# Products of the identity with itself ahead of TensorE's waits

## The chip, the cores and the metric

The kernel runs on one core of one Trainium2 chip. A core has TensorE (PE, matmuls; its weight loads are shown as PEld), VectorE (DVE), ScalarE (ACT), GpSimd (POOL) and SyncE (SP, which issues the DMAs). The metric is the device time of one execution in microseconds.

## The reference

The reference runs two small networks one after the other, all in float32, with batch 1, width 1024 and 512 latent tokens.

The first network has two layers over 512 latent and 256 context tokens. Scale, shift and gate vectors of each layer come from `silu(c) @ ada_w + ada_b`. Layer 0 joins differential attention (4 heads) with a bidirectional gated delta rule in chunks; layer 1 is neighbourhood attention with 8 heads of 128:

```python
for l in range(DEPTH):
    h = rms_norm(x, norm_mix[l]) * (1.0 + sc_m) + sh_m
    o, oc = even_mixer(...) if l % 2 == 0 else odd_mixer(...)
    x = x + g_m * o
    hf = rms_norm(x, norm_ffn[l]) * (1.0 + sc_f) + sh_f
    x = x + g_f * swiglu(hf, ffn_w_in[l], ffn_w_out[l])
```

The second network puts 16 meta tokens ahead of the 512 and has two layers, each with forgetting attention (8 heads of 64) beside chunked retention (4 heads of 128), an output projection and a gated feed-forward. A last rmsnorm gives the result. None of this is changed.

## The kernel before

Activations stand transposed in SBUF, `x[p, k, t]` with 8 slices k of 128 features. A float32 product is made of three fp32r products: an operand is split in a high and a low part, and `w_hi*act_hi + w_hi*act_lo + w_lo*act_hi` is summed in PSUM (eight banks, `ps[:, bank, 0:512]`). All weights pass through a ring of two slots (j = 0, 1): SP loads `raw`, ACT makes `w_hi` (L315, `hi_ready`), POOL makes `w_lo` (L368, `lo_ready`), PE multiplies and tells `block_done`, upon which ACT splits the next tile of that slot.

Each engine walks the same list of stages (`walk`) in its own program, and semaphores alone order them; inside an engine the program order holds. The stages: load, first norm, `front` (56 items, two for each weight block, that make the inputs of layer 0's mixer, with attention units behind items 31 and up), `gates_tab`, `delta`, `post`, then norms (`norm_rows`), `gate_up`/`down` feed-forward halves, `near` (layer 1's mixer), `project` (an output projection), and for each layer of the second network `second` (56 items again), projection and feed-forward, at last `final`.

What the change touches, with the lines of the kernel before:

- `pe_project` (L399) and `pe_gate_up` (L417): both wait for `lo_ready` and for the PSUM tiles (`tile_read`) or `gate_ready`, and then run `pe_products_fresh` (L394), which waits for `parts_ready` for each k. The ordinary turns behind them are L380. `project` has a fresh part three times: in layer 1 (with 7 of 8 slices begun) and in each layer of the second network (none begun).
- `pe_norm_rows`: sums of squares (L573, L576, `norm_sums`), then the scales spread over all partitions (L580, behind `norm_scale`). It runs seven times, with 6, 4 or 5 chunks of 128 tokens.
- `pe_front`: `item(at)` are the products L1050; `event` are small products and transposes (L1092, L1098, L1103) behind `front_square` and, before that, `front_post_read`; `turn(u)` (L1113) transposes the attention weights of unit u, `scores(u)` is L1123 to L1128, `weigh(u)` is L1135. In item at (u = at - 31) PE does turn(u-1), scores(u), weigh(u-1). DVE, in the same item, does `shift(u)`, `combine(u)` (ends with L1403, `diff_p`) and then `take(u-1)` (L1408, `diff_taken`). `turn(u)` waits for `diff_p` u+1, `diff_copied` u and `diff_taken` u, so for combine(u) and take(u-1).
- `end_phase` (L259) drains PE, ACT and DVE and lets each go on when all three have drained. It stands ahead of `gates_tab` (L839) and ahead of `delta`. In `gates_tab` ACT runs four silu (L826) and then reads L839's result (L828); at the start of `delta` POOL makes a table (L1818) that PE's L1455 needs.
- `pe_delta` has chunk steps `st` of `decay` (L1455), `turn_first` (L1474) and `level` (L1534, L1546, L1552). `pe_post` mixes `sums` (L1631), `spread(e)` (L1640) and `products(k)` (L1621).
- `near`: `turn(u)` is L1949 behind `near_p` and `near_copied`. `second`: `item` is L2235, `event` L2270 to L2287, `chunk_raw` L2296 and L2298, `turn(u)` L2327 behind `fox_p` and `fox_copied`, `weigh` L2367. An event waits for `post_read` of the event before it.

Of the kernel before, what the change touches and what calls it, by code (L numbers as in the profile page):

```python
# [20 lines left out]
P = 128  # L21
# [3 lines left out]
T = CTX + LAT  # L25
# [117 lines left out]
def build(nc, dram, out):  # L143
    with ExitStack() as ctx:
# [225 lines left out]


        def pe_products(pe, j, hi, lo, halves, kt, last=None):

            for k in range(kt):
                if k == kt - 1 and last is not None:
                    pe.wait_ge(s["tile_read"], last)
                w = slice(k * P, (k + 1) * P)
                for wt, acts in ((w_hi, hi), (w_hi, lo), (w_lo, hi)):
                    for b, (c0, cn) in enumerate(halves):
                        mm = pe.matmul(ps[:, 2 * j + b, 0:cn], wt[:, j, w], acts[:, k, c0:c0 + cn],  # L380
                                       start=(k == 0 and wt is w_hi and acts is hi), stop=(k == kt - 1 and wt is w_lo))
            mm.then_inc(s["block_done"], 1)
# [16 lines left out]
        def pe_project(pe, n, acts, halves, turns):  # L399
# [10 lines left out]
            if fresh is not None:  # L410
                pe.wait_ge(s["lo_ready"], b0 + SLOTS)
                pe.wait_ge(s["tile_read"], read0 + SLOTS)
                pe_products_fresh(pe, halves, fresh, n.pop("begun"))
            with pe.Fori(1, turns) as i:
                turn(i)

        def pe_gate_up(pe, n, halves, ada=None):  # L417
# [16 lines left out]
            for a, b, group in stretches(11, ada):  # L434
                if a == 0 and fresh is not None:
                    pe.wait_ge(s["lo_ready"], b0 + SLOTS)
                    pe.wait_ge(s["gate_ready"], g0 + 1)
                    pe_products_fresh(pe, halves, fresh)
                    a = 1
                if a < b:  # L440
                    if ada is not None and group is not None:
                        pe.wait_ge(s["ada_blank"], 2)
                    each(pe, a, b, lambda i: turn(i, group))
# [125 lines left out]
        def pe_norm_rows(pe, n, halves):  # L569
            chunks = norm_chunks(halves)  # L570
            pe.wait_ge(s["squares_added"], n.at("squares_added") + KD - 1)
            for i, (c, _) in enumerate(chunks):
                pe.matmul(ps[:, 7, 2 * i:2 * i + 2], nscr[:, 3, c:c + P], ones[:, 0:2], start=True, stop=True)  # L573
            pe.wait_ge(s["squares_ready"], n.at("squares_ready") + KD)
            for i, (c, _) in enumerate(chunks):
                mm = pe.matmul(ps[:, 7, 16 + 2 * i:18 + 2 * i], nscr[:, 1, c:c + P], ones[:, 0:2], start=True, stop=True)  # L576
            mm.then_inc(s["norm_sums"], 1)
            pe.wait_ge(s["norm_scale"], n.at("norm_scale") + 1)
            for i, (c, cn) in enumerate(chunks):
                mm = pe.matmul(norm_row[:, P * i:P * i + cn], norm_scales[:, 2 * i:2 * i + 1].to_broadcast([P, P]), ident[:, P - cn:P],  # L580
                               start=True, stop=True)
            mm.then_inc(s["norm_rows"], 1)

        def act_norm_rows(act, n, halves):
# [247 lines left out]

        def pe_gates_tab(pe, n):
            pe.wait_ge(s["tables_landed"], 32)
            pe.wait_ge(s["step_dve"], 2)
# [206 lines left out]
        def pe_front(pe, n):  # L1042
            fresh = n.pop("fresh")

            def products(at, k):
# [6 lines left out]
                if k == KD - 1:  # L1052
                    mm.then_inc(s["front_done"], 1)

            def item(at):
                if at % 2 == 0:
                    pe.wait_ge(s["lo_ready"], at // 2 + 1)
# [4 lines left out]
                elif at == 0:  # L1062
                    for k in range(KD):
                        pe.wait_ge(s["parts_ready"], fresh + k + 1)
                        products(0, k)
                        products(1, k)
# [16 lines left out]

            def event(kind, i):
                ev = front_no[kind, i]
                if ev:
                    pe.wait_ge(s["front_post_read"], ev)
                if kind == "turn":
                    h = i % 2
# [15 lines left out]

            def turn(u):
                _, _, nk = diff_unit(u)
                pe.wait_ge(s["diff_p"], u + 1)
                if u:
                    pe.wait_ge(s["diff_copied"], u)  # L1110
                    pe.wait_ge(s["diff_taken"], u)
                for t in range(nk // P):
                    mm = pe.transpose(ps[:, 5 + t // 4, (t % 4) * P:(t % 4 + 1) * P], dz[:, u % 2, 0, t * P:(t + 1) * P], ident)  # L1113
                mm.then_inc(s["diff_turned"], 1)
# [24 lines left out]
            for at in range(ITEMSF):  # L1139
# [9 lines left out]
                if front_event(at):  # L1149
                    event(*front_event(at))  # L1150
                if at >= 31:
                    u = at - 31
                    if u:
                        turn(u - 1)
                    if u < UNITSF:
# [291 lines left out]
        def pe_delta(pe, n):  # L1447
            inc = lambda mm: mm.then_inc(s["step_pe"], 1)

            def decay(st):  # L1450
                after(pe, "pool", st, "lam")
                if st:
# [16 lines left out]

            def turn_first(st):  # L1470
                after(pe, "dve", st, "lab")
                for d, e in EIGHT:
# [63 lines left out]

            def level(st, l):
                after(pe, "pool", st, f"b{l}")
                if l == 1:
# [72 lines left out]
        def pe_post(pe, n):  # L1612
# [13 lines left out]
            def sums():  # L1626
# [5 lines left out]
                mm.then_inc(s["post_sums"], 1)  # L1632

            def spread(e):
                pe.wait_ge(s["post_scale"], 1)
# [15 lines left out]
            spread(0)  # L1651
            spread(1)
            products(4)
            spread(2)
            products(5)
            spread(3)
            products(6)
            products(7)

        def act_post(act, n):  # L1660
# [220 lines left out]
        def pe_near(pe, n):  # L1881
# [61 lines left out]

            def turn(u):
                pe.wait_ge(s["near_p"], u + 1)
                if u >= 1:
                    pe.wait_ge(s["near_copied"], u)
                for t in range(6):
                    mm = pe.transpose(ps[:, 4 + t // 4, (t % 4) * P:(t % 4 + 1) * P], near_z[:, u % 2, t * P:(t + 1) * P], ident)  # L1949
# [23 lines left out]

            def step(u):
                if u:
                    turn(u - 1)
                if u < UNITS:
# [15 lines left out]
            for u in range(28, UNITS + 1):  # L1993
                step(u)
                for k in NEAR_PARTS.get(u - 1, ()):
# [231 lines left out]
        def pe_second(pe, n, l):  # L2227
# [34 lines left out]

            def event(kind, i):
                ev = event_no[kind, i]
                if ev:
                    pe.wait_ge(s["post_read"], ev0 + ev)
                if kind == "decay":
                    pe.wait_ge(s["f_cum"], l + 1)
# [46 lines left out]

            def turn(u):
                j, i = second_unit(u)
                pe.wait_ge(s["fox_p"], u0 + u + 1)
                if u0 + u >= 1:
                    pe.wait_ge(s["fox_copied"], u0 + u)  # L2320
                if j is None:
                    for t, (c0, rows) in enumerate(CHUNK):
# [48 lines left out]
            for at in range(ITEMS2):  # L2371
# [4 lines left out]
                if first:  # L2376
                    event(*first)
                if 24 <= at < 29:
                    chunk_raw(at - 24)
                if 25 <= at < 30:  # L2380
                    chunk_sums(at - 25)
                u = UNIT_BEHIND.get(at)
                if u is not None:
                    if u:
                        turn(u - 1)
                    if u < UNITS2:
# [598 lines left out]
```

## Time and profile before

| | us |
|---|---|
| median of 3 runs | 3759.21 |
| lowest, highest | 3750.0, 3761.66 |
| the profiled execution | 3764.94 |
| its span, first to last instruction | 3763.1 |
| PE busy in the span | 3514.9 (93%) |
| DVE busy | 1657.5 (44%) |
| ACT busy | 1269.6 (34%) |
| POOL busy | 1044.1 (28%) |
| mean granted TensorE clock | 0.967 |

The profile is of one execution. Its page gives the busy time of each engine, the busy share of 40 equal slices in tenths, and the granted clock of TensorE in tenths of full speed. A window row gives a stretch, its length, the busy time of the engines in it with the number of instructions, the granted clock, and the DMA engines' share and GB/s. A timeline row gives start, length, engine, line, operation, what is written and read, the shape and how many instructions are merged; in square brackets stands how long the engine was idle before and who ended that. A wait row gives the waiting line, who released it, the total, how many times, and the longest.

### The profile page before, as it was taken

The page shows a single profiled execution, that of the slowest core. Times are in us where ns is not written, and L with a number is a line of the kernel's source. Part 1 is how long each engine was busy: PE and PEld are TensorE (multiplying, and loading weights), DVE is VectorE, ACT ScalarE, POOL GpSimd, SP SyncE. Part 2 cuts the span into 40 slices and gives each one's busy share as a digit, 9 for nine tenths or more (in the row PEclk, how much of TensorE's full clock was granted, in tenths as well). Part 3 has the DMA queues.
Part 4 walks back from the last instruction along what each step waited for, and adds up shares of the span by engine and source line. Part 5 has one row for each costly group of instructions (what it writes and reads, how often), then busy time and mean ns, then how long its engine had stood idle before and what let it go on. Part 6 is the DMA issues. An engine that isn't in the chain of part 4 may idle for free.

```text
span 3763.1 us, 59797 instructions
## 1 busy us (share of the span) xinstructions
PE 3514.9 (93%) x24152; PEld 3044.4 (81%) x24152; DVE 1657.5 (44%) x2656; ACT 1269.6 (34%) x1808; POOL 1044.1 (28%) x432
## 2 busy tenths in 40 slices
PE   6998878889999999999999999998999999989998
PEld 4777667777788788788778888978999988778887
DVE  4967654435221223565543245455322454553132
ACT  3544432223111111355544223254432232544222
POOL 1211112212222222121134442222344422224443
PEclk9999889989999999899999999999999999989999
DMA  4310000001432312111123232111222311122322
GB/s 192 129 68 29 30 1 2 2 12 61 179 123 84 140 64 65 34 40 45 41 84 100 90 102 66 63 41 62 78 95 84 100 62 57 46 67 84 100 95 89
DMA packets 65309, 273.56 MB, mean 73 GB/s; under 512 B 9840, under 2 KB 10992, under 8 KB 62064
## 3 DMA queue, kind: packets, MB, share of 16 engines
q1 hardware_dynamic: 61120, 268.04, 20.8%
q10 hardware_dynamic: 4016, 3.03, 0.3%
q8 instruction: 131, 2.15, 0.2%
q14 instruction: 42, 0.34, 0.0%
HBM read 268.95 MB, written 2.10 MB: 72 GB/s over the span
## 4 chain that ended last, share of the span: by engine, by line
issue 60%; PE 20%; POOL 11%; DVE 6%; ACT 1%; DMA 1%; POOLq 0%; SPq 0%; ACTq 0%; DVEq 0%
POOL w_lo L368 10%; PE ps L380 9%; PE ps L1050 3%; DVE arena L1341 2%; DVE arena L1327 1%; DMA raw<-in_even_in 1%; PE ps L1135 1%; PE ps L1546 1%; PE ps L1552 0%; PE ps L1113 0%; DVE arena L1348 0%; PE ps L1455 0%; PE ps L1123 0%; PE ps L1126 0%; POOLq L365 0%
## 5 line engine op out<-in xcount | busy, mean ns | idle before, releaser
L368 POOL TENSOR_TENSOR w_lo<-raw,w_hi 128x1024 fp32r<-128x1024 f32 (+1 forms) x380 | 971.6, 2557 | 2437.6 <-ACT w_hi L315 2437.6
L315 ACT CAST w_hi<-raw 128x1024 fp32r<-128x1024 f32 (+1 forms) x380 | 419.8, 1105 | 1492.4 <-PE ps L380 1170.3
L380 PE MATMUL ps<-act_hi,w_hi 128*128 128x512 f32 (+2 forms) x2304 | 654.4, 338 | 16.6 <-POOL w_lo L368 11.1
L380 PE MATMUL ps<-act_lo,w_hi 128*128 128x512 f32 (+2 forms) x2304 | 651.9, 337 | 0.0
L380 PE MATMUL ps<-act_hi,w_lo 128*128 128x512 f32 (+2 forms) x2304 | 651.5, 337 | 0.0
L380 PEld LDWEIGHTS ps<-act_hi,w_hi 128*128 128x128 f32 x2304 | 406.5, 189 | 77.5 <-issue 24.3
L380 PEld LDWEIGHTS ps<-act_hi,w_lo 128*128 128x128 f32 x2304 | 408.6, 188 | 47.7
L380 PEld LDWEIGHTS ps<-act_lo,w_hi 128*128 128x128 f32 x2304 | 408.5, 189 | 46.0
L512 DVE TENSOR_TENSOR nscr<-nscr,ps 128x512 f32<-128x512 f32 (+2 forms) x132 | 69.7, 556 | 779.7 <-PE ps L380 756.8
L380 PE MATMUL ps<-ff_hi,w_hi 128*128 128x512 f32 (+2 forms) x1056 | 297.1, 336 | 0.0
L380 PE MATMUL ps<-ff_hi,w_lo 128*128 128x512 f32 (+2 forms) x1056 | 297.0, 336 | 0.0
L380 PE MATMUL ps<-ff_lo,w_hi 128*128 128x512 f32 (+2 forms) x1056 | 296.9, 336 | 0.0
L2235 PE MATMUL ps<-act_hi,w_hi 128*128 128x272 f32 (+1 forms) x896 | 274.0, 306 | 12.0 <-DVE act_lo L635 6.7
L2235 PE MATMUL ps<-act_lo,w_hi 128*128 128x272 f32 (+1 forms) x896 | 260.8, 291 | 0.0
L2235 PE MATMUL ps<-act_hi,w_lo 128*128 128x272 f32 (+1 forms) x896 | 260.5, 291 | 0.0
L517 DVE TENSOR_TENSOR ff_lo<-nscr,ff_hi 128x512 f32 (+3 forms) x88 | 211.7, 2406 | 10.8
L380 PEld LDWEIGHTS ps<-ff_hi,w_hi 128*128 128x128 f32 x1056 | 186.5, 188 | 21.0
L380 PEld LDWEIGHTS ps<-ff_lo,w_hi 128*128 128x128 f32 x1056 | 186.5, 188 | 20.9
L380 PEld LDWEIGHTS ps<-ff_hi,w_lo 128*128 128x128 f32 x1056 | 186.5, 188 | 20.9
L2235 PEld LDWEIGHTS ps<-act_hi,w_hi 128*128 128x128 f32 x896 | 176.2, 197 | 24.7 <-issue 11.2
L2235 PEld LDWEIGHTS ps<-act_lo,w_hi 128*128 128x128 f32 x896 | 176.6, 197 | 0.9
L1050 PE MATMUL ps<-act_hi,w_hi 128*128 128x256 f32 (+1 forms) x448 | 164.8, 368 | 13.2 <-DVE act_lo L640 8.4
(420 smaller groups left out, 5716.1 us busy)
## 6 DMA issues: line engine op xcount, KB each, us to landing
raw<-in_gu SPq DMA_DIRECT2D x176, 512.0 KB, 3.3
arena<-in_ada SPq DMA_DIRECT2D x24, 2048.0 KB, 8.2
raw<-in_dn SPq DMA_DIRECT2D x64, 704.0 KB, 4.1
raw<-in_in SPq DMA_DIRECT2D x56, 512.0 KB, 3.3
raw<-in_even_in SPq DMA_DIRECT2D x28, 512.0 KB, 3.5
raw<-in_odd_in SPq DMA_DIRECT2D x24, 512.0 KB, 3.3
raw<-in_out SPq DMA_DIRECT2D x16, 512.0 KB, 3.3
raw<-in_even_out SPq DMA_DIRECT2D x8, 512.0 KB, 3.4
```

Of the source, the lines that this page charges most:

```text
L315: act.copy(w_hi[:, j, 0:cols], raw[:, j, 0:cols]).then_inc(s["hi_ready"], 1)
L368: pool.tensor_tensor(w_lo[:, j, 0:cols], raw[:, j, 0:cols], w_hi[:, j, 0:cols].bitcast(F32), ALU.subtract).then_inc(s["lo_ready"], 1)
L380: mm = pe.matmul(ps[:, 2 * j + b, 0:cn], wt[:, j, w], acts[:, k, c0:c0 + cn], start=(k == 0 and wt is w_hi and acts is hi), stop=(k == kt ...
L512: ins = dve.tensor_tensor(nscr[:, 1, h0:h0 + hn], nscr[:, 0, h0:h0 + hn], ps[:, 2 + b, 0:hn], ALU.mult)
L517: dve.tensor_tensor(ff_lo[:, i, c0:c1], product, ff_hi[:, i, c0:c1].bitcast(F32), ALU.subtract).then_inc(s["tile_read"], 2)
L1050: mm = pe.matmul(ps[:, h, 0:cn], wt[:, b % 2, w], a[:, k, c0:c0 + cn], start=(k == 0 and wt is w_hi and a is act_hi), stop=(k == KD - 1 an ...
L1135: mm = pe.matmul(ps[:, 6, 2 * P:3 * P], dv[e % 2][:, j, :], dpt[:, u % 2, j * P:(j + 1) * P], start=(j == 0), stop=(j == nk // P - 1))
L1327: ins = dve.scalar_tensor_tensor(acc, gd[:, m, j:j + GN], v("conv", 5 * m + j), acc, ALU.mult, ALU.add)
L1341: dve_link(dve, n, dve.reciprocal(r, r))
L1546: mm = pe.matmul(pblk(2, d, e, b), blk(DEC_B if l % 2 else LAB_B, d, e, b), blk(X, d, e, b), start=True, stop=True)
L2235: mm = pe.matmul(ps[:, h, 0:cn], wt[:, b % 2, w], a[:, k, TOK2 + c0:TOK2 + c0 + cn], start=(k == 0 and wt is w_hi and a is act_hi), stop=( ...
```

## The change

A helper `hold(pe, beats, bank)` issues `beats` products of the identity with itself (128 x 128 float32, 128 columns out) into the last 128 columns of a PSUM bank that nobody reads at that point. It is called at some 40 places of PE's program; with the repeats of stages that is 484 products in 68 groups. Three helpers `turn` also get another order of their waits: the wait for the attention weights (`diff_p`, `near_p`, `fox_p`) now stands behind the products, the other waits ahead of them. In the post stage three waits for `post_y` are added ahead of groups of 4. No other engine's program is changed. The diff, cut to its core:

```diff
+        def hold(pe, beats, bank):
+            for _ in range(beats):
+                pe.matmul(ps[:, bank, 3 * P:4 * P], ident, ident, start=True, stop=True)
@@ pe_project
                 pe.wait_ge(s["lo_ready"], b0 + SLOTS)
                 pe.wait_ge(s["tile_read"], read0 + SLOTS)
-                pe_products_fresh(pe, halves, fresh, n.pop("begun"))
+                begun = n.pop("begun")
+                hold(pe, 3 if begun else 16, 4)
+                pe_products_fresh(pe, halves, fresh, begun)
@@ pe_gate_up
                     pe_products_fresh(pe, halves, fresh)
+                    if halves[-1][0] + halves[-1][1] - halves[0][0] < T:
+                        hold(pe, 8, 7)
@@ pe_norm_rows
+            hold(pe, 2, 4)
             pe.wait_ge(s["squares_ready"], n.at("squares_ready") + KD)
...
             mm.then_inc(s["norm_sums"], 1)
+            hold(pe, 3, 4)
             pe.wait_ge(s["norm_scale"], n.at("norm_scale") + 1)
...
             mm.then_inc(s["norm_rows"], 1)
+            hold(pe, 13 if len(chunks) > 5 else 9, 7)
@@ pe_gates_tab
+            hold(pe, 28, 5)
             pe.wait_ge(s["tables_landed"], 32)
             pe.wait_ge(s["step_dve"], 2)
@@ pe_front
+            item_beats = {13: 4, 25: 13}
+            event_beats = {6: 3, 10: 6, 14: 9, 18: 9, 32: 3, 46: 15}
+            turn_beats = {36: 15, 42: 15, 48: 15, 52: 13, 54: 10}
             def item(at):
+                hold(pe, item_beats.get(at, 0), 2)
...
                     for k in range(KD):
+                        hold(pe, 3 if k else 16, 3)
                         pe.wait_ge(s["parts_ready"], fresh + k + 1)
...
                     pe.wait_ge(s["front_post_read"], ev)
+                hold(pe, beats, 7)
...
-            def turn(u):
+            def turn(u, beats=0):
                 _, _, nk = diff_unit(u)
-                pe.wait_ge(s["diff_p"], u + 1)
                 if u:
                     pe.wait_ge(s["diff_copied"], u)
                     pe.wait_ge(s["diff_taken"], u)
+                hold(pe, beats, 5)
+                pe.wait_ge(s["diff_p"], u + 1)
@@ pe_delta, first step only: decay, turn_first, level 1
+                    hold(pe, 17, 5)
                 after(pe, "pool", st, "lam")
+                    hold(pe, 11, 6)
                 after(pe, "dve", st, "lab")
+                    hold(pe, 7, 6)
                 after(pe, "pool", st, f"b{l}")
@@ pe_post, ahead of products(4), (5), (6) with e = 1, 2, 3
+            def hold_free(e):
+                pe.wait_ge(s["post_y"], e)
+                hold(pe, 4, 6 - 2 * (e % 2))
...
             products(7)
+            hold(pe, 9, 4)
@@ near: turn in steps 28 and 29
+                step(u, {28: 5, 29: 7}.get(u, 0))
@@ pe_second
                     pe.wait_ge(s["post_read"], ev0 + ev)
+                hold(pe, beats, 7)
...
+                    event(*first, 6 if at == 36 else 0)
...
+                    hold(pe, {27: 3, 28: 4}.get(at, 0), 6)
                     chunk_raw(at - 24)
...
+                        turn(u - 1, {51: 11, 53: 4}.get(at, 0))
```

`turn` of `near` and of `second` have the same new order as the front's: `near_copied` or `fox_copied`, the products (bank 4), then `near_p` or `fox_p`.

## Rows read from the trace of the kernel before

**Rows 1.** The page: busy time, tenths of 40 slices, granted clock of each slice.

```profile
PE 3514.9 (93%) x24152; PEld 3044.4 (81%) x24152; DVE 1657.5 (44%) x2656; ACT 1269.6 (34%) x1808; POOL 1044.1 (28%) x432
...
PE   6998878889999999999999999998999999989998
...
PEclk9999889989999999899999999999999999989999
```

**Rows 2.** Windows over all 45 half-clock stretches: length, PE busy, granted clock.

```profile
299.70:303.10 3.40, 3.27 (x11) 0.50 0.00 0
...
815.10:825.30 10.20, 10.20 (x41) 0.50 0.00 0
...
sum 242.50, PE 199.10; mean PE 4.42
```

**Rows 3.** Waits of TensorE: who waited for whom, us, times, longest us.

```profile
PE ps L1113 <- DVE arena L1408: 20.3, 8, 4.0
PE ps L1103 <- ACT arena L1178: 14.6, 8, 4.5
PE ps L380 <- POOL w_lo L368: 11.1, 6, 2.6
PE ps L839 <- DVEq L259: 7.1, 1, 7.1
PE ps L1621 <- DVE act_lo L1681: 5.9, 3, 2.0
```

**Rows 4.** Timeline, bursts of products at either clock: start, length, engine, line, count.

```profile
513.25 3.75 PE L1455 MATMUL ps<-masks,pa 128*128 128x128 f32 x16 [4.45 <-POOL pa L1818]
519.22 1.95 PE L1467 MATMUL ps<-arena 128*128 128x128 f32 x16
...
2293.74 2.32 PE L580 MATMUL ps<-base,small 128*128 128x128 f32 x10 [1.04 <-DVE small L595]
...
3035.94 1.29 PE L580 MATMUL ps<-base,small 128*128 128x128 f32 x10 [0.86 <-DVE small L595]
```

**Rows 5.** Timeline around the gap that ends at 299.83.

```profile
298.46 1.02 DVE L1403 SCALAR_TENSOR_TENSOR arena<-arena,small 128x768 f32<-128x768 f32 x1
299.40 0.28 DVE L1408 COPY arena<-ps 128x128 f32<-128x128 f32 x1
...
299.83 0.66 PE L1113 MATMUL ps<-base,arena 128*128 128x128 f32 x2 [4.02 <-DVE arena L1408]
```

**Rows 6.** Timeline around the phase end at 506.

```profile
506.04 3.05 ACT L826 ACTIVATE arena<-arena 128x770 f32<-128x770 f32 x4 [4.15 <-DVEq L259]
506.06 1.04 PE L839 MATMUL ps<-gates,masks 128*128 128x24 f32 x4 [7.12 <-DVEq L259]
...
510.38 0.21 ACT L828 ACTIVATE gates<-ps 128x48 f32<-128x48 f32 x1
...
511.21 1.89 POOL L1818 TENSOR_TENSOR pa<-masks,gates 128x1024 f32<-128x1024 f32 x1 [59.40 <-DVEq L259]
```

**Rows 7.** Timeline ahead of the first output projection of the second network.

```profile
2583.96 2.35 POOL L368 TENSOR_TENSOR w_lo<-raw,w_hi 128x1024 fp32r<-128x1024 f32 x1 [7.41 <-ACT w_hi L315]
2584.45 3.05 DVE L668 TENSOR_TENSOR act_lo<-arena,act_hi 128x528 fp32r<-128x528 f32 x2 [0.49 <-ACT act_hi L663]
...
2587.02 0.78 PE L394 MATMUL ps<-act_hi,w_hi 128*128 128x264 f32 x2 [4.22 <-DVE act_lo L668]
```

**Rows 8.** Timeline ahead of item 36 of the second network's front.

```profile
2465.14 0.42 DVE L2527 COPY raw<-ps 128x272 f32<-128x272 f32 x1
...
2465.95 0.55 PE L2280 MATMUL ps<-base,raw 128*128 128x128 f32 x3 [1.72 <-DVE arena L2586]
```

**Rows 9.** Windows over 18 half-clock stretches behind gaps, PE alone.

```profile
214.30:217.70 3.40, 3.40 (x10) 0.50 0.00 0
...
3379.20:3381.40 2.20, 2.08 (x8) 0.50 0.00 0
sum 66.50, PE 61.11; mean PE 3.40
```

**Rows 10.** Window 100 to 213: busy PE, PEld, DVE, ACT, POOL.

```profile
100.00:213.00 113.00, 101.84 (x566) 79.56 (x564) 109.98 (x93) 56.74 (x84) 24.10 (x9) 0.97 0.36 134
```

More of the change, by code:

```diff
@@ L1082, in gate_turn, with event @@
                 mm.then_inc(s["step_pe"], 1)
-            def event(kind, i):
+            def event(kind, i, beats=0):
                 ev = front_no[kind, i]
@@ L1149, in pe_front @@
                 if front_event(at):
-                    event(*front_event(at))
+                    event(*front_event(at), event_beats.get(at, 0))
                 if at >= 31:
@@ L1153, in pe_front @@
                     if u:
-                        turn(u - 1)
+                        turn(u - 1, turn_beats.get(at, 0))
                     if u < UNITSF:
@@ L1450, in decay @@
             def decay(st):
+                if not st:
+                    hold(pe, 17, 5)
                 after(pe, "pool", st, "lam")
@@ L1470, in turn_first @@
             def turn_first(st):
+                if not st:
+                    hold(pe, 11, 6)
                 after(pe, "dve", st, "lab")
@@ L1537, in level @@
             def level(st, l):
+                if not st and l == 1:
+                    hold(pe, 7, 6)
                 after(pe, "pool", st, f"b{l}")
@@ L1652, in pe_post @@
             spread(1)
+            hold_free(1)
             products(4)
             spread(2)
+            hold_free(2)
             products(5)
             spread(3)
+            hold_free(3)
             products(6)
             products(7)
+            hold(pe, 9, 4)
         def act_post(act, n):
@@ L1942, in post, with turn @@
                 mm.then_inc(s["post_done"], 1)
-            def turn(u):
-                pe.wait_ge(s["near_p"], u + 1)
+            def turn(u, beats=0):
                 if u >= 1:
                     pe.wait_ge(s["near_copied"], u)
+                hold(pe, beats, 4)
+                pe.wait_ge(s["near_p"], u + 1)
                 for t in range(6):
@@ L1972, in weigh, with step @@
                 mm.then_inc(s["near_out"], 1)
-            def step(u):
+            def step(u, beats=0):
                 if u:
-                    turn(u - 1)
+                    turn(u - 1, beats)
                 if u < UNITS:
@@ L1993, in pe_near @@
             for u in range(28, UNITS + 1):
-                step(u)
+                step(u, {28: 5, 29: 7}.get(u, 0))
                 for k in NEAR_PARTS.get(u - 1, ()):
@@ L2261, in logits, with event @@
                 mm.then_inc(s["f_logits"], 1)
-            def event(kind, i):
+            def event(kind, i, beats=0):
                 ev = event_no[kind, i]
@@ L2314, in chunk_sums, with turn @@
                 mm.then_inc(s["r_sums"], 1)
-            def turn(u):
+            def turn(u, beats=0):
                 j, i = second_unit(u)
-                pe.wait_ge(s["fox_p"], u0 + u + 1)
                 if u0 + u >= 1:
                     pe.wait_ge(s["fox_copied"], u0 + u)
+                hold(pe, beats, 4)
+                pe.wait_ge(s["fox_p"], u0 + u + 1)
                 if j is None:
@@ L2376, in pe_second @@
                 if first:
-                    event(*first)
+                    event(*first, 6 if at == 36 else 0)
                 if 24 <= at < 29:
+                    hold(pe, {27: 3, 28: 4}.get(at, 0), 6)
                     chunk_raw(at - 24)
@@ L2384, in pe_second @@
                     if u:
-                        turn(u - 1)
+                        turn(u - 1, {51: 11, 53: 4}.get(at, 0))
                     if u < UNITS2:
```

## The prediction

> **What bounds the kernel now.** I read the page first, for what TensorE (PE) lacks. It is busy in 93% of the span, and the row of tenths has no slice under 6; the granted clock dips, most in slices 5, 6 and 9 [rows 1]. So PE's stream sets the end nearly everywhere, and two things can be won: the gaps, and the matmuls that run at the lower of the clock's two levels (1.2 instead of 2.4 GHz). The windows over all stretches with granted clock 0.5 give the size of the second: 45 stretches, 242.5 us, in which PE is busy for 199.1 us [rows 2]. At the full clock that work would take half, so the ceiling is 99.6 us. The change doesn't shorten a gap; it fills gaps with work so that the clock stays. The waits of PE then tell which gaps there are and who ends them [rows 3]. For each gap I asked a question that decides the sign: where in the program order do the new products stand, before all waits that keep the gap open, or behind one of them?
>
> The Trainium skill ("TensorE: Matmul & The Clock Gate", Terms) prices a throttle as throttled time times one minus the granted share, which would make the ceiling 121 us of 242.5. By the windows a good part of that time PE has nothing to do, and the sum below goes by the busy time.
>
> **The price of a product.** A product of the identity with itself is two MATMUL records of 128 columns, as L1455, L1467 and L580 have them. At the full clock 16 records (8 products) of L1467 take 1.95 us and 10 records (5 products) of L580 take 1.29: three products more cost 0.66, so 0.22 us each. The same five at half clock take 2.32, 1.03 more, so 0.43 us each [rows 4]. By the walk through the stages 484 products are issued: 484 x 0.22 = 106 us of PE work that is only free where PE would idle.
>
> **Products that stand behind the wait that ends the gap.** These cost in full.
> - *The five turns of the first front* (items 36, 42, 48 with 15 products, 52 with 13, 54 with 10: 68). The edit moves the wait on diff_p behind the products, but leaves diff_copied and diff_taken ahead of them. In the trace diff_p comes from DVE L1403 and diff_taken from L1408, the very next instruction: L1403 ends at 299.48, L1408 at 299.68, L1113 starts at 299.83, and the wait is put down to L1408 [rows 5]; so are all 8 gaps of this line, 20.3 us, the longest 4.0 [rows 3]. In the code DVE runs combine(u) and then take(u-1), and turn(u) waits for both. The products thus begin when the gap is over. Cost 68 x 0.22 = 15.0 us, for behind each gap the clock is at 0.5 as before (299.70 to 303.10 [rows 2]), and what the products spend of that stretch the real work is spared. PE's next waits in this stretch hang on its own scores, so nothing takes the delay back. No gain.
> - *28 products ahead of the gate tables.* They stand behind the end of the phase, on which L839 waits until 506.06 [rows 6]. PE has idled for 7.1 us, so they begin at half clock. Ends: 28 x 0.22 = 6.2, 28 x 0.43 = 12.0. I take one half-clock stretch of 3.4 us (8 products) and 20 x 0.22: 7.8. Then L839's 12 records at full clock, 1.3: done at 515.2 instead of 508.8. ACT needs it at 510.38 (L828, behind its table load), so 5 us come through. After that 17 products (3.7 us) stand behind the next phase end, from which POOL L1818 needs 1.89 and the wait about 2.0: +1.7. Together +6.7, ends 4 and 13.
> - *16 products ahead of each of the two output projections of the second network.* They stand behind lo_ready. POOL L368 ends at 2586.31, DVE L668 lets L394 go at 2587.02 [rows 7]: 3.5 us of products, 0.7 of it in the gap, +2.8 each, +5.6. At half clock up to 6.2 each.
> - *Item 36 of the second network's front*, twice: behind post_read, which DVE L2527 gives at 2465.56; L2280 starts at 2465.95 [rows 8]. 6 x 0.22 less 0.35: +1.0 each. Item 53 has 4 products in a gap of about 0.7: +0.2 each. Together +2.4.
>
> Sum of the costs: 15.0 + 6.7 + 5.6 + 2.4 = 29.7 us.
>
> **Products that stand ahead of the wait.** The seven norms (2, 3 and 13 or 9 products), the projection's 3, the 8 behind a fresh gate block, events 6 to 46, items 0, 13 and 25, the delta stage's 11 and 7, the post stage and the near attention all have counts whose time at 0.22 lies under their gaps (15 products, 3.3 us, where L1103 waits up to 4.5; 4, 0.9 us, where L1621 waits 2.0; 8, 1.8 us, where L380 waits up to 2.6 [rows 3]). What hides them is that gap; a group that starts at half clock would take twice its time and overrun. Their gain is the half-clock stretch that follows. I took the 18 stretches behind such gaps whose work isn't held up by something else, and in the norms only L576 and L580 (the products with fresh parts behind them wait for DVE in any case): PE is busy in them for 61.1 us, so 30.6 us is the most they give [rows 9]. The 11 products of the second network's item 51 find no gap of their own, but the one of 2.9 us behind them is DVE's, and they use it up; I cost them at nothing, with 2.4 each if DVE is late too. In items 5 to 25 of the first front nothing is won: DVE is busy for 109.98 of 113 us [rows 10], and what PE gains there it waits for again at item 25.
>
> Of the 30.6 I take 24. The clock also fell where PE was fully busy (815.10 to 825.30, L1631's two-column products [rows 2]), and each filled gap keeps a rest of 0.3 to 1 us, so some stretches will stay or come back elsewhere. Ends: 15 and 36 (with short stretches that the list leaves out).
>
> **Net:** +29.7 - 24 = +5.7 us. The profiled execution took 3764.94 us (span 3763.1 and 1.8 around it), so its like would be 3770.6. It lies 5.7 above the median of the runs, 3759.21; the median after is then 3764.9, and as the slower ends of the costs reach further than the faster ones I put it at 3766.
>
> **Rivals.**
> - *Every group fills its gap* (my reading of diff_taken and of the phase end is wrong, or these come early). Then 29.7 us fall away but for a few, and the turns' own stretches are won too: about 20 us of half-clock work in five places, 10 us. 3759 + 3 - 27 - 10: 3725. For it: all counts fit the gaps' length. Against: rows 5 and 6. The Trainium skill (the same page, "Why this matters for your kernels") says to leave no idle gaps between bursts of matmuls, by which each filled gap is a gain; it doesn't say what holds when the filler itself comes late. Chance 0.11.
> - *More of the gains come*, 32 or over, and the costs at their lower ends (25): 3751 to 3745. For it: 18 stretches are all over 3 us or at a chain's step. Chance 0.14.
> - *The late groups run at half clock and don't spare the real work* (slower). Place: the five turns, the tables, the two projections, each behind 4 to 7 us of idle time. If 8 products in each of these 8 places cost 0.43 and the clock still is low for the transposes and scores behind them, 8 x 8 x 0.21 = 13 us come on top of 29.7; with 20 of gain: +23, 3782. It decides from the point where the stretch at half clock outlasts the products. Chance 0.17.
> - *The products don't hold the clock* (the change doesn't do what it says): no gain, all costs, +30: 3789. Against it: L1467's like products run at a full clock all through the delta stage. Chance 0.06.
>
> **How the numbers follow.** The forecast (3755 to 3778) has 0.52. From 0.3% (11.3 us, about what a measurement of this kernel tells from no change) on either side: the first rival and most of the second are faster, 0.11 + 0.10; the slower two and about a third of the forecast's own width are slower, 0.17 + 0.06 + 0.17; the rest, 0.39, is within. The range runs from 3740 to 3788: it leaves out the first rival and the last, 0.17.
>
> **What would show it.** In the trace after: L1113's five gaps should still be there, now in front of the products (idle, then 30 or 20 records of the new line, then L1113), and the same at 506 ahead of L839; if instead the products follow at once on L1092 or L1050 and end before L1408, I am wrong. The new line's records should take 0.11 us each at the full clock. The half-clock stretches at the norms, at 832 to 849 and behind the fresh gate blocks should be gone. By 500 us the kernel should be some 10 us behind, by 530 some 15, and from 830 on it should win back some 8 to 10. It would also be wrong if DVE turned out to set the pace of the first front, for then late products cost less than their length.

## The result and the profile after

The changed kernel takes 3775.93 us (median of 5 executions, 3774.12 to 3776.64); the kernel before, in 5 executions beside it, 3759.21. The ratio is 1.0041 [1.0022, 1.0061]. A second measurement, with 12 executions of the changed kernel and 23 of the one before, gives 3775.91 and 1.0043 [1.0028, 1.0057]. The change costs 15 to 17 us. The forecast was 3766, in a range of 3740 to 3788.

The profiled execution took 3776.25 us, its span is 3774.4. Its page (busy time; busy tenths of TensorE in 40 slices; granted clock):

```profile
PE 3587.9 (95%) x25120; PEld 3123.1 (83%) x25120; DVE 1659.5 (44%) x2656; ACT 1270.0 (34%) x1808; POOL 1044.4 (28%) x432
...
PE   7998888889999999999999999999999999999998
...
PEclk9999989999999999899999999999999999999999
```

Beside [rows 1]: PE is busy for 73.0 us more, and idle for 61.7 us less (248.2 before, 186.5 after; span less busy time). So the gaps were largely filled, and yet the span grew by the difference, 11.3 us. Of the five slices with clock 8 in [rows 1], 5, 9 and 36 have come up to 9; 6 (behind the first front) and 17 (the near attention) have not.

The windows over the 23 stretches with granted clock 0.5 (window, length, PE busy with its records, clock, DMA share, GB/s; the last stretch of the program is left out here and in [rows 2]):

```profile
298.20:301.60 3.40, 3.40 (x17) 0.51 0.00 0
...
506.50:520.20 13.70, 6.78 (x26) 0.50 0.00 0
...
830.70:840.90 10.20, 10.20 (x42) 0.50 0.01 2
...
1557.80:1571.50 13.70, 13.70 (x84) 0.50 0.13 39
...
sum 115.80, PE 106.78; mean PE 4.64
```

45 stretches have become 23, and the time in which PE works at half clock has gone from 199.1 us [rows 2] to 106.8. Half of the difference, 46 us, is an estimate of what the clock gives back. The products do hold the clock. What they cost is seen in the waits of PE (line of the waiting instruction, who it waited for; total us, times, longest). L375 is the new line, and L1429, L1134, L852, L399 and L385 are L1408, L1113, L839, L394 and L380 of before:

```profile
PE ps L375 <- DVE arena L1429: 18.4, 5, 4.0
PE ps L375 <- DVEq L259: 7.8, 2, 6.9
PE ps L375 <- POOL w_lo L368: 7.1, 2, 3.6
PE ps L375 <- DVE arena L2625: 3.4, 2, 1.7
```

In [rows 3] it was real work that waited for L1408, for the phase end and for w_lo. Now the new products wait, in eleven gaps of 36.7 us together. They stand behind the wait, don't fill the gap, and the real work stands behind them. The timeline shows it (start, length, engine, line, records; in brackets the idle time before and who ended it):

```profile
298.06 5.21 PE L375 MATMUL ps<-base 128*128 128x128 f32 x30 [4.02 <-DVE arena L1429]
303.11 0.82 PE L1134 MATMUL ps<-base,arena 128*128 128x128 f32 x6
...
515.07 8.90 PE L375 MATMUL ps<-base 128*128 128x128 f32 x56 [6.92 <-DVEq L259]
523.81 0.52 PE L852 MATMUL ps<-gates,masks 128*128 128x24 f32 x4
...
525.26 0.21 ACT L840 ACTIVATE gates<-ps 128x48 f32<-128x48 f32 x1 [5.88 <-PE ps L852]
526.07 5.69 PE L375 MATMUL ps<-base 128*128 128x128 f32 x34 [0.85 <-DVEq L259]
...
2595.84 5.25 PE L375 MATMUL ps<-base 128*128 128x128 f32 x32 [3.56 <-POOL w_lo L368]
2600.84 0.50 PE L399 MATMUL ps<-act_hi,w_hi 128*128 128x264 f32 x2
```

At 298.06 the same 4.02 us of idle time as in [rows 5] lie ahead of the 15 products, not behind them. They take 5.05 us, because they start in the stretch at half clock (298.20 to 301.60); L1134 behind them then runs at full clock.

**The same instruction in two traces.** The two kernels issue the same 24152 weight loads apart from the new line's. So the start of the n-th load in one trace less its start in the other tells how far one kernel is behind at that place, and the difference between two places is what the stretch between them cost. Behind 290 us after stands at -1.8; behind each of the first two turns it is 3.5 us later; by 495 us it is 9.0 behind, at the start of the gate tables 17.6, by 530 us 15.6, and by 2480 us 11.6. "By place" means this below.

### The profile page after: what moved, and what is told of

Same layout as the page of the kernel before. It is cut to its first block, busy times and chain, and to the rows that moved or that the text cites. A ratio compares the mean times of both kernels' runs of the same rounds, so it can differ in the third digit from the quotient of the medians.

```text
span 3774.4 us, 61718 instructions
## 1 busy us (share of the span) xinstructions
PE 3587.9 (95%) x25120; PEld 3123.1 (83%) x25120; DVE 1659.5 (44%) x2656; ACT 1270.0 (34%) x1808; POOL 1044.4 (28%) x432
## 4 chain that ended last, share of the span: by engine, by line
issue 59%; PE 20%; POOL 11%; DVE 6%; ACT 1%; DMA 1%; POOLq 0%; SPq 0%; DVEq 0%; ACTq 0%
POOL w_lo L368 10%; PE ps L385 9%; PE ps L1063 3%; DVE arena L1362 2%; DVE arena L1348 1%; PE ps L375 1%; DMA raw<-in_even_in 1%; PE ps L1573 1%; PE ps L1156 0%; DVE arena L1369 0%; PE ps L1579 0%; PE ps L1134 0%; POOLq L365 0%; PE ps L1478 0%; POOL delta_bufs L1870 0%
## 5 line engine op out<-in xcount | busy, mean ns | idle before, releaser
L385 PE MATMUL ps<-act_hi,w_hi 128*128 128x512 f32 (+2 forms) x2304 | 651.9, 337 | 9.3 <-POOL w_lo L368 3.7
L385 PE MATMUL ps<-act_lo,w_hi 128*128 128x512 f32 (+2 forms) x2304 | 650.1, 336 | 0.0
L385 PE MATMUL ps<-act_hi,w_lo 128*128 128x512 f32 (+2 forms) x2304 | 649.5, 336 | 0.0
L385 PEld LDWEIGHTS ps<-act_hi,w_hi 128*128 128x128 f32 x2304 | 404.9, 188 | 69.1 <-issue 22.2
L385 PEld LDWEIGHTS ps<-act_hi,w_lo 128*128 128x128 f32 x2304 | 407.1, 188 | 47.5
L385 PEld LDWEIGHTS ps<-act_lo,w_hi 128*128 128x128 f32 x2304 | 406.9, 188 | 45.9
L385 PE MATMUL ps<-ff_hi,w_hi 128*128 128x512 f32 (+2 forms) x1056 | 297.1, 335 | 0.0
L385 PE MATMUL ps<-ff_lo,w_hi 128*128 128x512 f32 (+2 forms) x1056 | 297.0, 335 | 0.0
L385 PE MATMUL ps<-ff_hi,w_lo 128*128 128x512 f32 (+2 forms) x1056 | 297.0, 335 | 0.0
L385 PEld LDWEIGHTS ps<-ff_hi,w_lo 128*128 128x128 f32 x1056 | 186.5, 188 | 21.0
L385 PEld LDWEIGHTS ps<-ff_lo,w_hi 128*128 128x128 f32 x1056 | 186.5, 188 | 21.0
L385 PEld LDWEIGHTS ps<-ff_hi,w_hi 128*128 128x128 f32 x1056 | 186.5, 188 | 20.9
L2271 PEld LDWEIGHTS ps<-act_hi,w_lo 128*128 128x128 f32 x896 | 173.6, 194 | 0.0
```

Source lines behind the costliest of these rows:

```text
L2271: mm = pe.matmul(ps[:, h, 0:cn], wt[:, b % 2, w], a[:, k, TOK2 + c0:TOK2 + c0 + cn], start=(k == 0 and wt is w_hi and a is act_hi), stop=( ...
```

## The experiments

The medians are of each kernel's own executions. The kernel before ran beside every one of them; over all these measurements it has 87 executions, with a median of 3760.3 us and a spread from 3734 to 3772. The ratios are to the ones of the same measurement.

**1. Without the late groups, and with them alone.** The first takes away all groups that I had counted as costs (but item 53's 4 products):

```diff
-                hold(pe, 3 if begun else 16, 4)
+                hold(pe, 3 if begun else 0, 4)
...
-            hold(pe, 28, 5)
...
-            turn_beats = {36: 15, 42: 15, 48: 15, 52: 13, 54: 10}
+            turn_beats = {}
...
-                    hold(pe, 17, 5)
+                    hold(pe, 0, 5)
...
-                    event(*first, 6 if at == 36 else 0)
+                    event(*first, 0)
```

> The kernel after without the groups that I had found behind the wait that ends their gap: the 68 products of the five front turns, the 28 ahead of the gate tables and the 17 behind the next phase end, the 16 ahead of each of the two output projections of the second network, and item 36's 6. All groups ahead of their waits stay. My theory (late groups cost 29.7 us in full, the others give 24): some 29 us less than the kernel after, 3746, and 13 to 24 us less than the kernel before. Rival (all groups fill their gaps): taking them away gives back half-clock stretches and wins nothing, 3776 or more. Rival (the kernel after lost its time in the groups I counted as gains): under 10 us less than the kernel after.

Measured: 3740.89 us (8 executions), 0.9954 [0.9937, 0.9970] of the kernel before, and 35.0 us less than the kernel after, where some 29 were expected. With the late groups out, the change is a gain.

The second has only these groups: all the others are taken out of the kernel after. The new order of the waits in `turn` and the three waits for `post_y` stay in it, so it is the kernel before with the late groups and these two small things.

> The kernel before with only the late groups: 68 products in the five front turns, 28 + 17 at the gate tables, 2 x 16 ahead of the second network's two output projections. Item 36's are left out. My theory: 15.0 + 6.7 + 5.6 = 27 us more than the kernel before, and by place: 15 between 300 and 500 us, 5 to 7 at the gate tables, 5 to 6 at the projections. Rival (they fill gaps and give the clock back): no more than the kernel before, by as much as 30 us less.

In one point the kernel differs from this text: item 36's 6 products are in it, so that my theory's number is 29.3, not 27. Measured: 3794.31 us (5 executions), 1.0096 [1.0075, 1.0116], 37.8 us over the kernel before in the same measurement, 34.0 over the 3760.3 of all its executions, 28.5 in the profiled executions. The rival, that these groups fill their gaps, is out by both kernels.

By place, in us:

| late group | predicted | this kernel less before |
|---|---|---|
| five turns | 15.0 | 14.3 |
| gate tables, 28 + 17 | 6.7 | 7.4 |
| the two projections | 5.6 | 3.3 + 1.9 |
| item 36, twice | 2.0 | 1.4 + 1.4 |
| sum | 29.3 | 29.7 |

**2. One group taken out at a time.** Each is the kernel after with one edit: `turn_beats = {}`; the 28 and the 17 at the gate tables out; the projections' 16 and item 36's 6 out.

> The kernel after without the 68 products of the five front turns; every other group stays. My theory (each late product costs its full-clock length, 0.22 us): 15 us less than the kernel after. By the positions of TensorE's instructions in the kernel after and in the one without any late group, which part by 16 us between 257 and 495 us: 16 to 17 less. Rival (the products spare no real work at half clock: 8 in each of five groups cost 0.43 for nothing): 23 to 24 less.

> The kernel after without the 28 products ahead of the gate tables and the 17 behind the next phase end. My prediction: 6.7 us less than the kernel after. By the positions of TensorE's instructions in the kernel after and in the one without late groups: 8.6 at the first group and nearly nothing at the second, so 8 to 9. Rival (VectorE and ScalarE hide part of it downstream, as the prediction took for 3.8 of the 11.5 us): under 5.

> The kernel after without the 16 products ahead of each of the second network's two output projections and without item 36's 6 in each of its two fronts. My prediction: 5.6 + 2.0 = 7.6 us less than the kernel after. If the three removals in this and its two sister kernels add up to the 35 us between the kernel after and the one without late groups, this one is 10 to 11 us less. If the three sum to clearly under 35, part of it is not a cost of any single group.

Measured, 12 executions each: 3757.68 (18.2 us less than the kernel after; ratio to before 0.9988 [0.9976, 0.9999]), 3763.03 (12.9 less; 1.0006 [0.9992, 1.0019]) and 3766.08 (9.8 less; 1.0008 [0.9998, 1.0019]). Each is worth something, and the turns most. But the three add up to 40.9, not to the 35.0 that all of them together are worth. By place the kernel after is later than the second of them by 7.1 us at the gate tables, and later than the third by 1.4 and 1.3 us at the two items 36 and by 2.7 and 2.8 at the two projections, near the 6.7 and 7.6 predicted. What the medians have over that is not at the places of the groups that were taken out.

**3. The turns' products doubled.** `turn_beats = {36: 30, 42: 30, 48: 30, 52: 26, 54: 20}` in the kernel after, measured twice.

> The kernel after with twice as many products in the five front turns: 30, 30, 30, 26, 20, so 68 more. The first products of each group already outlast the stretch at half clock, so each one more costs its full-clock length: 68 x 0.22 = 15 us more than the kernel after. Rival (products behind a gap run at half clock however many they are): 29 more. Rival (VectorE sets the pace of the first front, and TensorE has slack in it): under 8 more.

> The kernel with doubled turns once more. Its first six runs had a median 8 us over the kernel after, its profiled execution, the slowest of the six, 16.8 us over that of the kernel after. If each late product costs its full-clock length (15 us for 68), the median comes to 3787 to 3793 and the first six were a low sample; if the late products cost less the more there are, it stays near 3784.

Measured: 3783.97 and 3784.01 us (6 executions each), both 8.1 over the kernel after. Timeline of the second one's first turn:

```profile
299.19 8.27 PE L375 MATMUL ps<-base 128*128 128x128 f32 x60 [4.02 <-DVE arena L1429]
307.30 0.82 PE L1134 MATMUL ps<-base,arena 128*128 128x128 f32 x6
```

30 products take 8.11 us to the next instruction where 15 took 5.05 in the first trace of the kernel after: 3.06 for 15. By place, the doubled kernel falls behind the changed one (second trace of each) by 3.3 us at each of the first three turns and by 15.2 between 257 and 495 us: 0.22 per product, as predicted. Yet at the end only 8.4 of them are left in this pair of profiled executions. It wins 8 back later, at places where both kernels are the same code. The sums over its stretches at half clock show where from (before the last stretch): PE works in them for 90.2 us, in the kernel after's second trace for 109.6. Half the difference is 9.7 us. It isn't only this pair of traces: the median granted clock is 0.987 in the 12 executions of the doubled kernel and 0.984 in the 17 of the changed one. So the local price of a late product is settled, and the total isn't the sum of local prices. My theory's 15 fell for the total. What makes the clock fall less often in the doubled kernel is open.

**4. The same products, moved by one wait.** Only the turns, in the kernel after:

```diff
                 if u:
                     pe.wait_ge(s["diff_copied"], u)
+                hold(pe, beats, 5)
+                if u:
                     pe.wait_ge(s["diff_taken"], u)
-                hold(pe, beats, 5)
                 pe.wait_ge(s["diff_p"], u + 1)
```

> The kernel after with the same 484 products, only those of the turns moved by one wait: behind diff_copied, ahead of diff_taken. My theory (place decides, not number): the 15 to 16 us of the late turns come back, and with them half of what TensorE does in the stretches at half clock behind the five gaps, 3 to 5 us as the kernel with all late groups moved has it by 506 us; so 18 to 21 us less than the kernel after. Rival (the number decides, their time is paid anywhere, for VectorE's chain is held up by them): less than 5. Rival (the gap is filled but the clock falls all the same): 15.

Measured: 3751.21 us (12 executions), 0.9973 [0.9957, 0.9989] of the kernel before, 24.7 less than the kernel after. One wait moved turns the loss into a small gain, with all 484 products still there. The timeline of its first turn, first PE, then DVE (L1430 is `take`, L1425 what gives `diff_p`), and then the row of its waits that answers to L375 <- L1429:

```profile
294.06 3.51 PE L375 MATMUL ps<-base 128*128 128x128 f32 x30
298.15 0.88 PE L1135 MATMUL ps<-base,arena 128*128 128x128 f32 x6 [0.58 <-DVE arena L1430]
...
296.88 1.02 DVE L1425 SCALAR_TENSOR_TENSOR arena<-arena,small 128x768 f32<-128x768 f32 x1
297.81 0.28 DVE L1430 COPY arena<-ps 128x128 f32<-128x128 f32 x1
```

```profile
PE ps L1135 <- DVE arena L1430: 7.0, 11, 1.1
```

The products now run inside the gap, at full clock (30 records in 3.51 us), and 0.58 us of idle time are left of 4.02. No stretch at half clock follows: the next one begins at 318.30. The rival that their time is paid anywhere is out. By place this kernel pulls ahead of the kernel after (second trace) by 19.0 us between 290 and 495, in the 18 to 21 that I had expected; the medians have 24.7.

**5. All late groups moved.** As experiment 4, and the 28 ahead of the phase end, the 17 cut to 8, the projections' 16 ahead of `lo_ready` and `tile_read` (bank 7), item 36's out:

```diff
+                begun = n.pop("begun")
+                hold(pe, 0 if begun else 16, 7)
                 pe.wait_ge(s["lo_ready"], b0 + SLOTS)
                 pe.wait_ge(s["tile_read"], read0 + SLOTS)
-                begun = n.pop("begun")
-                hold(pe, 3 if begun else 16, 4)
+                hold(pe, 3 if begun else 0, 4)
@@ end of pe_front, ahead of the phase end
+            hold(pe, 28, 5)
@@ pe_gates_tab
-            hold(pe, 28, 5)
```

> The kernel after with the late groups moved ahead of the wait that ends their gap: in the turns between diff_copied and diff_taken, the 28 of the gate tables ahead of the end of the front's phase, the 16 of the projections ahead of lo_ready and tile_read; the 17 behind the next phase end cut to 8, item 36's left out. My theory (place decides): the cost falls away as in the kernel without the late groups, and the stretches behind these gaps run at full clock, so 5 to 12 us less than that kernel, near 3737. Rival (the stretches behind these gaps are paced by VectorE or ScalarE, and the clock is worth nothing there): the same as the kernel without the late groups within 3 us. Rival (these gaps are too long or too short for the counts and the clock falls all the same): some us more than it.

Measured: 3734.09 us (6 executions, 3728.27 to 3737.52), 0.9931 [0.9913, 0.9949] of the kernel before. It is the best of all, 26 us under the 3760.3 and 41.8 under the kernel after, and 6.8 under the kernel without late groups, inside the 5 to 12 of my theory. The two intervals against the kernel before overlap, so the 6.8 alone rests on medians whose ranges (3733.68 to 3750.94, 3728.27 to 3737.52) overlap too, and the two profiled executions differ by only 0.9 us. That the moved groups win anything over having none is likely, not shown. At the gate tables (the last 25 records of the 28 products):

```profile
491.75 2.96 PE L375 MATMUL ps<-base 128*128 128x128 f32 x25
496.16 0.62 PE L852 MATMUL ps<-gates,masks 128*128 128x24 f32 x4 [1.45 <-DVEq L259]
```

The idle time ahead of L852 is 1.45 where it was 7.12 [rows 6].

**6. Is it enough that TensorE is busy?** The kernel without late groups, with products that stream 2 columns of the identity; the weights are loaded as before.

```diff
-                pe.matmul(ps[:, bank, 3 * P:4 * P], ident, ident, start=True, stop=True)
+                pe.matmul(ps[:, bank, 3 * P:3 * P + 2], ident, ident[:, 0:2], start=True, stop=True)
```

> The kernel without the late groups, but every remaining product streams 2 columns of the identity instead of 128; the weights are loaded as before, and the counts are the same. If what holds the clock is only that TensorE has instructions to do, this takes as long as the kernel with 128 columns within 5 us, and its norms have no stretch at half clock. If what it streams counts (the stretch at half clock at 815 to 825 us of the kernel before, in which TensorE is fully busy with two-column products, speaks for that), the stretches behind the norms and the fresh gate blocks stay at half clock and the time is that of the kernel before, give or take 6 us.

Measured: 3770.34 us (12 executions), 1.0039 [1.0024, 1.0054]: 29.4 over the same kernel with 128 columns, and 13.9 over the kernel before. It isn't merely no help. Timeline and window of its first stretch, the first norm and what follows:

```profile
46.09 4.63 PE L375 MATMUL ps<-base 128*128 128x2 f32 x32
50.57 0.56 PE L1062 MATMUL ps<-act_hi,w_hi 128*128 128x256 f32 x1
```

```profile
48.70:76.00 27.30, 27.30 (x104) 0.50 0.00 1
```

The same stretch of the kernel before:

```profile
47.00:75.00 28.00, 20.56 (x92) 0.82 0.10 34
47.10:53.90 6.80, 3.48 (x11) 0.50 0.00 0
64.10:67.50 3.40, 3.40 (x13) 0.51 0.00 0
```

PE has a record under way in all of the 27.3 us, and the clock stays at 0.5 for the whole of them; in the kernel before, with 7.4 us of idle time in as long a window, it is at 0.5 for 10.2 us. By place the two-column kernel falls behind the one before by 7.7 us between 45 and 76 us, of 12.7 in all. Its 39 stretches hold 250.8 us of PE's work, against 96.1 in the kernel with 128 columns and 199.1 before. Neither side of what I had expected gave the 13.9. A part may be the length of the products themselves: 6 records take 1.27 us in this stretch, and 0.83 with 128 columns at full clock. What the products stream counts, not that there are some.

**7. The changed kernel again.**

> The changed kernel once more, with more executions on one chip, since its five runs lay within 3 us while those of the kernel before lie within 30. If five runs were enough: 3774 to 3777. If they stood for one side of a wider spread: a lower median, 3768 to 3773, and then the removal of the turns' products (18.3 us in the medians, 9.2 in the profiled executions) and their doubling (8.0 and 16.8) both come nearer to 15.

Measured: 3775.91 us (12 executions, 3770.54 to 3781.63). Five had been enough for the median, and the misfit between the median and the sum of the parts isn't one of too few executions of this kernel.

## Why the prediction was right, and where it wasn't

**Which products are late: right in every case.** L375 waits for DVE L1429 five times, for the phase end twice, for w_lo twice and for item 36's copy twice. Taking these groups out, moving them and adding them alone all show it.

**The price of a product: right.** 0.22 us at full clock (15 more take 3.06 alone, and put the rest back by 3.3), and the first ones of a late group, which run at half clock, take twice that.

**The five turns: 15.0 predicted, 14.3 by place.** That the products spare the real work what they themselves spend of the stretch at half clock was a step of the sum; L1134's 6 records in 0.82 us behind them, and 3.5 us per turn where unspared work would have given 5.05, bear it out. The rival of 3782 stood on its opposite.

**The gate tables: 6.7 predicted, 7.4 by place.** The stretch at half clock lasted until 520.2, so 12 products rather than 8 ran in it, and the 28 took 8.74 us, not 7.8. ScalarE's L840 came 5.9 us later behind L838 than in [rows 6] (5 predicted), and the 17 products held up L1478 by 3.5 (1.7 predicted), since most of them ran at half clock (526.90 to 530.30); behind them 2.3 us came back, as the delta stage's first products then ran at full clock: L1478's 16 records took 1.95 us, the same ones of L1455 3.75 [rows 4].

**Projections and item 36: 5.6 and 2.0 predicted, 5.2 and 2.8 by place.** At item 36 I had misread which copy ends the wait: not DVE L2527, whose end leaves 0.35 us, but L2586, which [rows 8] name as the releaser. In the trace after, the products start at 2474.97 behind L2625, the same copy; nothing of them is hidden, and 6 x 0.22 = 1.3 is the cost.

**The gains: 24 predicted; 26.5 between profiled executions, 15.6 or 19.4 in the medians.** This is a term that was mis-sized. By place the kernel without late groups wins 5.7 us between 299 and 506 us, 4.7 at the post stage (829 to 850), and 1.5 to 3.1 at each of four norms (1518, 1917, 2637 and 3378 us): the places are among those of [rows 9]. But the median of the kernel before is 3756.5 in that measurement (gain 15.6), over all its executions 3760.3 (gain 19.4), and the profiled execution took 3764.94. I took the stretches of one execution, itself above the median, and put the median after 5.7 us over the median before, as if the gains were the same in both. They aren't: the mean granted clock on record for 82 executions of the kernel before is 0.975 or 0.976 in the three shortest (3734.48 to 3739.88 us) and 0.964 or 0.965 in the three longest (3771.8 to 3772.07). 0.010 of 3760 us are 75 us fewer at half clock, and half of that is about the distance between them. A line through all 82 gives 0.41 us of time for each us at half clock, and [rows 2] have the same share: 99.6 of 242.5. So a shorter execution of the kernel before is one whose clock fell less, and has less to win back.

**The sum of costs: 29.7 predicted, 29.7 by place, 35.0 in the medians.** The other mis-sized term, though none of its parts is off by that much. Most of the rest is not at the places of the late groups. The profiled executions of the kernel without them and of the kernel after are 37.8 us apart, 8.1 more than the 29.7; 4.7 of the 8.1 arise between 537 and 2446 us of the kernel after, where no late group stands. The largest step is 4.9 us from 1555 to 1575, of which 1.6 come back by 1590, in code that is the same in both. It is the stretch 1557.80 to 1571.50 above, in which PE is fully busy and the clock at 0.5: 64 records of L1935 (operands of 31 partitions, 120 columns) take 6.66 us from 1559.28, and in the kernel without late groups 3.50. The same code in the kernel without late groups has these two stretches, of 10.2 us together:

```profile
1537.00:1540.40 3.40, 3.40 (x12) 0.50 0.00 0
1554.10:1560.90 6.80, 6.80 (x30) 0.50 0.00 0
```

Eight of the traces with whole products have the long stretch of 13.7 us there, and four don't (before, without late groups, late groups alone, without the turns), with no single group of products that would tell the two sorts apart (all eight have products in the turns, but so has the kernel of late groups alone). I take it that what work a stretch at half clock meets shifts with all that runs ahead of it; that is argued, not shown. The doubled turns, which win back 8 us in this way, and the three removals that sum to 40.9 may be of the same kind. What decides where a stretch falls in such work is open.

**The net.** Forecast +5.7, found +15.6 against the 3760.3 of all executions of the kernel before: 5.3 us more of costs and 4.6 us less of gains in the medians, on two terms of 30 and 24 that nearly cancel. Both errors point the same way, and the measured time stayed in the range because the range was wide, 48 us. The sign and the place of each cost are the forecast's, as are the signposts of time: 9.0 us behind by 495 (some 10 predicted), 15.6 by 530 (some 15), then 6.5 won back between 831 and 3070 us (8 to 10). Of the stretches at half clock that should be gone, those of 832 to 849 are (848 to 866 of the kernel after is at clock 1.00) and those at four of the seven norms; at the norms of 923, 1532 and 1930 us, 3.4 to 6.8 us are left, and the stretches in the second network's front (2336.00, 3076.70), which no group stood ahead of, stayed.

**The rivals.** "Every group fills its gap" is nearly true of the kernel of experiment 5, where most do: 3734. "The products don't hold the clock" is true of the two-column ones: 3770. "More of the gains come", 32 or over, is out: 26.5 between the profiled executions and less in the medians. The Trainium skill ("TensorE: Matmul & The Clock Gate", "Why this matters for your kernels") says to leave no idle gaps between bursts of matmuls. Both traces agree: with the gap cut from 4.02 to 0.58 us the clock stays up behind it, and with the late filler the 4.02 us of gap are still there, the clock falls, and only the burst behind the gap is longer.

## What to carry to other kernels

Work that is to keep TensorE's clock up must be issued ahead of every wait that keeps the gap open; read from the trace which wait ends the gap last, and from the producer's program order which comes last (here `take` behind `combine`, 0.2 us apart), for the same 484 products gave +15 us with the turns' 68 behind that wait and -10 with them ahead of it, in the same measurement. Where a forecast is the difference of two large terms, take the gains from more than one execution (the mean granted clock of each tells how far they differ), and test the two halves of the change alone.

## What the runs showed that I had not expected

- Instructions that stream next to nothing were no better for the clock than idle time, and in one stretch worse: with two-column products it stayed at 0.5 for 27.3 us of unbroken work, where with idle time of 7.4 us in as long a window it was low for 10.2 us.
- Fully busy PE work can itself be at half clock: 13.7 us in the near attention (84 records from 1557.80), 10.2 us behind 830.70, in the kernel after; the kernel before has 10.2 us at 815.10. The products ahead of the gaps did not take the second one away, and the first is longer than any that the kernel before has there.
- The local price of late products adds up (68 more: 15.2 us by 495 us, for 68 x 0.22 = 15.0), and the time of the whole kernel doesn't (8 us at the end).
- The executions of one kernel differ by how long the clock is down: the one before from 3734 to 3772 us, with 0.976 to 0.964 of the clock granted. The changed one lies between 3771 and 3782, at 0.985 to 0.982.
